# Two experts fixed as the first large items of a mixture-of-experts block, with their weights and rows taken ahead of the routing's tables

## The chip, the cores and the metric

The kernel runs on one core of a Trainium2 chip. The metric is the device time of one execution in microseconds; three executions of the kernel before took 1152.48 to 1156.72 us, with a median of 1153.77.

## What is computed

Two transformer blocks over 256 tokens of width 1024, all in fp32. The first has a pooled mixer, sparse attention, a memory cross-attention and a mixture of 32 experts. The second has two attentions and the mixture of 64 experts that the change is about. Cut to that part:

```python
scores = sigmoid(t @ w_router)                 # 256 tokens, 64 experts
sel = scores + e_bias
# of 8 groups of 8 experts the best 4 by the sum of their 2 best; then
_, eidx = top_k(sel within those groups, 8)
w = scores[eidx]; w = w / sum(w) * 2.5
gates = one_hot(eidx) * w
a = silu(t @ w_exp_gate[e]) * (t @ w_exp_up[e]) * gates[:, e]    # 1024 -> 256
routed = sum over e of a @ w_exp_down[e]                         # 256 -> 1024
out = routed + (silu(t @ w_sg) * (t @ w_su)) @ w_sd              # shared expert
```

The routing is known only when the kernel runs. An expert's weights are 3 MB: 2 MB for gate and up, 1 MB for down.

## The kernel before

**The work of the second block's experts.** After the routing, the rows of each expert are counted. Full tiles of 128 rows, and a rest of more than 64 rows, become *items*: one expert, up to 128 rows. A rest of 33 to 64 rows becomes half of a *duo*, a rest of up to 32 a quarter of a *small quad*. With the inputs used here there are 16 items, which a loop takes in 8 pairs, then 3 duos and 5 small quads. Items and duos differ in how results get back to the tokens: an item's 128 result rows of 1024 go to blocks of a DRAM buffer, `y_dram`, by an indirect store, and after the loop they are gathered by token; duos and quads are combined on PE. `y_dram` has `WHOLE` blocks of 128 rows, and all are first filled with finite values (L769), in eight DMAs that SP issues with the last eight weight loads of the block.

**Before the loop.** DVE ranks the rows of each expert, makes the tables of items (`tile_starts`, L2002–2080), and picks the rows of items 0 and 1 (`item_pick`, L2082). PE makes the tables' prefix sums and transposes (`ranked` L1003–1007, `slabs_started` L1018, `experts_turned` L1027), lists the tokens of all items (`tokens_listed`, L1037), and selects the rows of items 0 and 1 by matmuls against one-hot matrices (`rows_selected`, L1046, 32 records in the trace each; every fp32 matmul shows as two records). Rows of later items are gathered by POOL from a DRAM copy of the normed input. The shared expert's own matmuls (job `shgu`, L921) are set between the routing's steps. SP can load the first items' weights only when the list of experts stands in `item_expert`.

**The loop, one pair (items 2i and 2i+1).** Five engines follow one another by semaphores; each runs its own list in order.

- PE: gate/up of item 2i (L1195), gate/up of item 2i+1 with the transposes of item 2i's hidden values in its middle (L1216), then the two down projections (L1208).
- ACT: silu of each item (L1584), the copy of the transposed hidden values (L1590), then the two copies of results from PSUM into `ysb` (`results`, L1572–1579). `ysb` has two buffers, one per slot, so the copy of an item's results waits until the store of the item two before has landed:

```python
act.wait_ge(E("moe2_down_made"), j + 2)
if stored is not None:
    act.wait_ge(E(f"moe2_result_stored{slot}"), stored)      # 16 * i in pair i
```

- DVE: gates the hidden values (L2406), and turns gathered rows into the layout that PE reads (`take_rows`: transpose L2388, scaling L2393).
- POOL (L850–857): two sets of four indirect gathers (list copy L826, gathers L832), each of which waits for `moe2_rows_turned`, and behind them the two indirect stores of a pair (list copy L839, store L844):

```python
for s in range(2):
    pool.wait_ge(E("moe2_rows_turned"), i * 2 + s)
    pool.wait_ge(E("moe2_parts_listed"), 1)
    gather_parts(i * 2 + 2 + s, s, i + 1)
for s in range(2):
    store(i * 2 - 2 + s, s, i * 2 + s, i)
```

- SP: the weights of the pair after next, each load as soon as PE has made the product that read the buffer.

The first duo (`quad(1, …)`, L1096) waits for the last item's results to be copied out. Behind the duos the small quads follow, each with 12 MB of weights.

Of the kernel before, what the change touches and what calls it, by code (L numbers as in the profile page):

```python
# [61 lines left out]
ITEMS_LISTED = WHOLE + 2  # L62
PICK_STEPS, WEIGH_STEPS = 7, 4
LEAST_DUOS, LEAST_SMALL_QUADS = 3, 3
MAX_PAIRS = S * TAKES[2] // (SLAB + 1) // 2 + 1
# [76 lines left out]
def plan_groups():  # L142
# [49 lines left out]
    two += [("y.7.1", A), ("mla.o.0", A), ("mla.o.1", A)]  # L192
# [5 lines left out]
    two += [("rank2", V), ("shgu.0", V), ("start2", V), ("items2", V), ("shgu.1", V), ("tokens2", V), ("shT", A)]  # L198
# [30 lines left out]
def build_program(nc, A, out, dbg=None):  # L229
# [18 lines left out]
    with ctx:  # L248
# [58 lines left out]
        pairs_n = sb("pairs_n", [1, 4], I32)  # L307
# [51 lines left out]
        part_list = rw1.rearrange("p k n -> p (k n)")[:, 0:4 * (WHOLE + 2)].rearrange("p (g i) -> p g i", g=4).bitcast(U32)  # L359
# [60 lines left out]
        item_column = st[:, 392:395]  # L420
        place2 = yn.rearrange("p t n -> p (t n)")[:, 3 * P:3 * P + 2 * E2].rearrange("p (t e) -> p t e", t=2)
# [45 lines left out]
        def item_gate_up(s):  # L467
            return wring[:, 8192 + 4096 * s:8192 + 4096 * (s + 1)].rearrange("p (k n) -> p k n", k=8)

        def item_down(s):  # L470
            return wring[:, 16384 + 2048 * s:16384 + 2048 * (s + 1)].rearrange("p (k f n) -> p k f n", k=2, f=2)
# [3 lines left out]
        def _(sp):  # L475
# [43 lines left out]

            def items():  # L520
# [4 lines left out]
                def load_pair(i, again=False):  # L525
                    experts = []
                    for s in range(2):
                        k = i * 2 + s
                        if again:

                            sp.wait_ge(E("moe2_gate_up_made"), k)
                            sp.wait_ge(E("moe2_experts_listed"), 1)
                        elif s == 1:

                            load_item_down(0, experts[0])
                            sp.wait_ge(E("moe2_experts_listed"), 1)
                        experts.append(sp.value_load(item_expert[0:1, bass.ds(k, 1)], min_val=0, max_val=E2 - 1))
                        sp.dma_start(item_gate_up(s).rearrange("p k n -> p (k n)"), A["w2_pack"][bass.ds(experts[s], 1), :, 0:4096].rearrange("o p n -> p (o n)"))\
                            .then_inc(E(f"moe2_gate_up_loaded{s}"), 16)
                    for s in range(2):  # L540
                        if again:

                            sp.wait_ge(E("moe2_down_made"), i * 2 + s)
                        if again or s == 1:
                            load_item_down(s, experts[s])

                def load_item_down(s, e):
                    sp.dma_start(item_down(s).rearrange("p k f n -> p (k f n)"), A["w2_pack"][bass.ds(e, 1), :, 4096:6144].rearrange("o p n -> p (o n)"))\
                        .then_inc(E(f"moe2_down_loaded{s}"), 16)

                def load_first_lanes():

                    sp.wait_ge(E("bank_filled"), last_use("shgu"))
                    sp.wait_ge(E("moe2_experts_listed"), 1)
                    for j in range(2):
                        e = sp.value_load(item_duo[0:1, j:j + 1], min_val=0, max_val=E2 - 1)
                        load_duo(0, j, e)
                        load_duo(2, j, e)

                def load_first_halves(j):  # L560

                    sp.wait_ge(E("moe2_experts_listed"), 1)
                    e = sp.value_load(item_duo[0:1, j:j + 1], min_val=0, max_val=E2 - 1)
# [10 lines left out]
                load_pair(0)  # L574
                load_first_lanes()
                sp.wait_ge(E("xn_parts_stored"), 16)
                load_first_halves(0)
                load_pair(1, True)
                sp.wait_ge(E("bank_filled"), group_at["tokens2"][2])
                load_first_halves(1)  # L580
                load_ahead()
                with sp.Fori(2, pairs) as i:
                    load_pair(i, True)
# [83 lines left out]
            def small_quads(pairs):  # L667
# [20 lines left out]
                second = duo_experts(1)  # L688
                sp.wait_ge(E("moe2_gate_up_made"), pairs * 2)
                for j in range(2):  # L690
                    load_duo(1, j, second[j])
                small = quad_experts(duos)
                sp.wait_ge(E("moe2_gate_up_made"), pairs * 2 + 1)
                for j in (2, 3):
                    sp.dma_start(quad_w[:, 1, j, :], A["w2_pack"][bass.ds(small[j], 1), :, 2048:4096].rearrange("o p n -> p (o n)")).then_inc(E("moe2_ahead_loaded1"), 16)
                for j in range(2):
                    sp.wait_ge(E("moe2_down_made"), pairs * 2 + j)
                    sp.dma_start(quad_w[:, 2, j, :], A["w2_pack"][bass.ds(small[j], 1), :, 4096:6144].rearrange("o p n -> p (o n)")).then_inc(E("moe2_ahead_loaded2"), 16)
                sp.wait_ge(E("moe2_rows_copied"), pairs * 2 + 1)
# [3 lines left out]
                for g in (0, 2):  # L703
                    sp.wait_ge(E(freed[g]), 1)
                    for j in range(2):
                        load_duo(g, j, second[j])
# [46 lines left out]
            for n, job in enumerate(jobs[1]):  # L753
# [3 lines left out]
                elif n == 2:  # L757

                    sp.wait_ge(E("moe1_quad_gate_up_made"), quads_n)
# [2059 lines left out]
```

## Time and profile before

| what | value |
|---|---|
| median of 3 runs (range) | 1153.77 us (1152.48 to 1156.72) |
| profiled execution's span | 1149.5 us, some 4.3 us below that median |
| PE busy | 991.2 us, 86% of the span |
| DVE, ACT, POOL busy | 454.8, 205.0, 126.2 us |
| HBM read, written | 335.5 MB, 45.0 MB |
| expert loop of the second block | 793.0 to 941.5 us, 21.05 us a pair |
| duos, then small quads | from 941.5, to the end |

The profile shows one execution. Its time lies a few us below the runs' times, which hold the launch around the span as well; sums are made against the span. A row of a timeline gives the start, the duration, the engine, the line in the kernel, the operation, what it writes and reads, how many instructions are taken together (x32), and in brackets the idle time before it with the instruction or DMA that ended it. PE's granted clock is 1.00 at 2.4 GHz and 0.50 at 1.2 GHz.

### The profile page before, as it was taken

To read this page: it belongs to the slowest core of one execution; us is meant where nothing else is said; L and a number is where in the kernel's file an instruction comes from. 1 tells how busy PE (TensorE), PEld (TensorE's weight loads), DVE (VectorE), ACT (ScalarE), POOL (GpSimd) and SP (SyncE) were. 2 spreads that over 40 slices of the span, in tenths; PEclk is the share of its full clock that TensorE was granted. 3 is DMA by queue.
4 is the path that set the end of the run, shared out by engine and by line. 5 is a ranking of instruction groups with operands and counts; after the bars stand their busy time and mean duration, and the time that the engine had idled before them with its cause. 6 is when DMAs were issued, how large, how long until landed. Compare 5 with 4: busy or idle time off the path is not lost. (4 is left out here: it accounts for less than half of the span.)

```text
span 1149.5 us, 12811 instructions
## 1 busy us (share of the span) xinstructions
PE 991.2 (86%) x4469; PEld 477.6 (42%) x4469; DVE 454.8 (40%) x1043; ACT 205.0 (18%) x438; POOL 126.2 (11%) x167
## 2 busy tenths in 40 slices
PE   6999998887887777599999998797999998886777
PEld 3545543445332222144555545454444434332222
DVE  1796273234121111135836023646424425652224
ACT  2213311321111111110743212001111210000000
POOL 0000011100000000000000000014654523110000
PEclk9999998897998888989999998898999999998889
DMA  8543388989899999971799876578999999999997
GB/s 320 220 175 118 138 319 327 389 355 375 330 397 422 422 422 420 419 186 48 261 388 372 310 288 256 203 293 318 393 397 368 367 357 331 364 383 422 422 419 288
DMA packets 73829, 373.59 MB, mean 325 GB/s; under 512 B 19263, under 2 KB 21555, under 8 KB 45947
## 3 DMA queue, kind: packets, MB, share of 16 engines
q1 hardware_dynamic: 62379, 328.54, 73.1%
q0 software_dynamic: 11408, 44.50, 10.1%
q8 instruction: 25, 0.41, 0.1%
q14 instruction: 17, 0.14, 0.0%
HBM read 335.52 MB, written 44.99 MB: 331 GB/s over the span
## 5 line engine op out<-in xcount | busy, mean ns | idle before, releaser
L921 PE MATMUL bank<-wring,hT 128*128 128x512 f32 (+3 forms) x608 | 249.1, 569 | 7.8 <-DVEq L1787 3.8
L1096 PE MATMUL bank<-wring,kT 128*32 128x512 f32 x944 | 123.8, 667 | 53.1 <-DMA wring<-in_w_pack 50.5
L921 PEld LDWEIGHTS bank<-wring,hT 128*128 128x128 f32 x608 | 112.8, 198 | 132.8 <-issue 122.2
L1195 PE MATMUL bank<-wring,qT 128*128 128x512 f32 x256 | 114.4, 599 | 2.7 <-DVE qT L2362 2.7
L1096 PEld LDWEIGHTS bank<-wring,kT 128*32 128x32 f32 x944 | 31.7, 121 | 139.7 <-issue 74.6
L1046 PE MATMUL bank<-kT,x 128*128 128x128 f32 x576 | 77.9, 300 | 13.0 <-DVEq L1787 12.6
L1046 PEld LDWEIGHTS bank<-kT,x 128*128 128x128 f32 x576 | 74.7, 213 | 26.9 <-DVEq L1787 14.3
L1136 PE MATMUL bank<-yT 128*128 128x512 f32 x128 | 62.9, 617 | 21.6 <-DVE yT L2305 5.8
L1125 PE MATMUL bank<-wring,yT 128*32 128x512 f32 x512 | 63.0, 611 | 15.1 <-ACT yT L1606 10.3
L1195 PEld LDWEIGHTS bank<-wring,qT 128*128 128x128 f32 x256 | 48.4, 193 | 59.9 <-issue 56.7
L921 PE MATMUL bank<-wring,yT 128*128 128x512 f32 x160 | 70.2, 595 | 0.7 <-ACT yT L1512 0.7
L832 POOL DMA_INDIRECT PRT<-xn_parts_dram,part_now x64 | 65.7, 1027 | 28.4 <-issue 17.2
L2297 DVE TENSOR_TENSOR PRT<-bank,PRT 128x256 f32<-128x256 f32 x16 | 6.8, 425 | 139.1 <-ACT PRT L1604 137.9
L1208 PE MATMUL bank<-wring,PRT 128*128 128x512 f32 x128 | 57.6, 592 | 0.0
L888 POOL COPY kmT_vm<-tmp 128x1024 f32<-128x1024 f32 x2 | 2.1, 1039 | 472.2 <-DVEq L1787 472.2
L1604 ACT ACTIVATE PRT<-bank 128x256 f32<-128x256 f32 x16 | 6.1, 384 | 257.0 <-PE bank L1096 257.0
L1512 ACT ACTIVATE wring<-bank 128x512 f32<-128x512 f32 (+3 forms) x40 | 21.8, 563 | 155.2 <-PE bank L921 153.5
L1136 PEld LDWEIGHTS bank<-yT 128*128 128x128 f32 x128 | 21.8, 189 | 64.9 <-issue 17.9
L921 PEld LDWEIGHTS bank<-wring,yT 128*128 128x128 f32 x160 | 29.9, 190 | 39.1 <-issue 37.9
L2406 DVE TENSOR_TENSOR PRT<-bank,PRT 128x256 f32<-128x256 f32 x16 | 6.8, 425 | 85.8 <-ACT PRT L1584 77.0
L1125 PEld LDWEIGHTS bank<-wring,yT 128*32 128x32 f32 x512 | 13.6, 110 | 51.7 <-issue 30.4
L1208 PEld LDWEIGHTS bank<-wring,PRT 128*128 128x128 f32 x128 | 23.7, 190 | 26.8 <-issue 26.8
(387 smaller groups left out, 1057.4 us busy)
## 6 DMA issues: line engine op xcount, KB each, us to landing
wring<-in_w_pack SPq DMA_DIRECT2D x144, 1024.0 KB, 17.3
wring<-in_w_pack SPq DMA_DIRECT2D x76, 512.0 KB, 14.4
y_dram<-gateB SPq DMA_DIRECT2D x8, 4096.0 KB, 19.5
wring<-in_w_pack SPq DMA_DIRECT2D x16, 2048.0 KB
wring<-in_w_ada POOLq DMA_DIRECT2D x24, 1024.0 KB, 8.3
wring<-in_pack_z.0 SPq DMA_DIRECT2D x1, 2048.0 KB, 10.7
wring<-in_pack_z.2 SPq DMA_DIRECT2D x1, 2048.0 KB, 17.7
wring<-in_pack_z.3 SPq DMA_DIRECT2D x1, 2048.0 KB, 8.9
```

The source lines that it names most:

```text
L832: pool.indirect_dma_start(xg[:, slot, 256 * g:256 * (g + 1)], None, xn_parts_dram, bass.IndirectOffsetOnAxis(ap=part_now[:, slot, g:g + 1] ...
L921: mm = nc.tensor.matmul(b[:, 0:n], lhs(k, t), w[:, k, c0:c0 + n], start=(k == 0), stop=(k == nk - 1))
L1046: mm = nc.tensor.matmul(bank[:, banks[k // 4], (k % 4) * P:(k % 4 + 1) * P], x[:, t, k * P:(k + 1) * P], sel[:, t, :], start=(t == 0), sto ...
L1096: mm = nc.tensor.matmul(bank[lane[j], 0, :], xqT[:, k, lane[j]], w[:, (k % 4) * 512:(k % 4 + 1) * 512], start=(k == 0), stop=(k == KD - 1))
L1125: mm = nc.tensor.matmul(bank[lane[j], 2 + half, :], hidqT[:, f, lane[j]], quad_w[:, 2, 2 + j // 2 if duo else j, c0:c0 + 512], start=(f == ...
L1136: mm = nc.tensor.matmul(bank[:, 4 + 2 * t + half, :], mix[:, t * P:(t + 1) * P], ysq[:, half, :], start=first, stop=False, skip_group_chec ...
L1195: mm = nc.tensor.matmul(bank[:, s, :], xT[:, s, k, :], item_gate_up(s)[:, k, :], start=(k == 0), stop=(k == KD - 1))
L1208: mm = nc.tensor.matmul(bank[:, 2 + 4 * s + half, :], hidT[:, s, f, :], item_down(s)[:, half, f, :], start=(f == 0), stop=(f == 1))
L1512: drained(nc.scalar.activation(dst, src, func, scale=scale))
L1604: nc.scalar.activation(silq, bank[:, 0, 0:FF], ACT.Silu).then_inc(E(f"moe{n}_quad_silu_made"), 1)
L2297: V.tensor_tensor(hidq, bank[:, 0, FF:2 * FF], silq, ALU.mult).then_inc(E(f"moe{n}_quad_hidden_made"), 1)
L2406: V.tensor_tensor(hid[:, s, :], bank[:, s, FF:2 * FF], sil[:, s, :], ALU.mult).then_inc(E("moe2_hidden_made"), 1)
```

## The change

The two experts whose `e_bias` is highest are always the first two items, with all of their rows up to 128, whatever the routing says. Which they are is known from the bias alone (`fixed_ranked`, `fixed_listed`, beside the second attention; two small matmuls on PE spread them). So SP loads their 6 MB ahead of the routing, and their rows are picked from the ranks alone (`fixed_picked`) before the tables of items exist. Items 2 and 3 are now selected by PE as well, so POOL's first gathers are for items 4 and 5, and DVE's count of turned rows starts at 3 (`items_opened`). DVE's loop gates an item before it turns gathered rows. `y_dram` has 36 blocks instead of 64, filled in four DMAs at earlier jobs. The first duo's down weights get a buffer of their own, and two of the second duo's loads are issued before the loop. ACT's `results` and the POOL loop's stores keep their text.

```diff
-WHOLE = 64
+WHOLE = 36
+FIXED_ITEMS = 2
+Y_FILLS = 4
...
-    two += [("rank2", V), ("shgu.0", V), ("start2", V), ("items2", V), ("shgu.1", V), ("tokens2", V), ("shT", A)]
+    two += [("shgu.0", V), ("rank2", V), ("shgu.1", V), ("start2", V), ("shT", A), ("items2", V), ("tokens2", V)]
...
@@ SP, jobs of the second block
+                if job[0] == "shgu":
+                    for s in range(FIXED_ITEMS):
+                        load_fixed_gate_up(s)
                 load_job(job[0])
+                if job[0] == "wout2.0":
+                    load_fixed_downs()
...
-                if n >= len(jobs[1]) - 8:
+                if 4 <= n < 4 + Y_FILLS:
...
@@ SP, items
-                load_pair(0)
-                load_first_lanes()
                 sp.wait_ge(E("xn_parts_stored"), 16)
                 load_first_halves(0)
-                load_pair(1, True)
+                load_first_lanes()
+                load_pair(1)
                 sp.wait_ge(E("bank_filled"), group_at["tokens2"][2])
                 load_first_halves(1)
                 load_ahead()
+                for j in range(2):
+                    load_duo(1, j, duo_expert(1, j))
...
@@ POOL
                 for s in range(2):
-                    gather_parts(2 + s, s, 1)
-                pool.wait_ge(E("y_filled"), 16 * 8)
+                    gather_parts(4 + s, s, 1)
+                pool.wait_ge(E("y_filled"), 16 * Y_FILLS)
                 with pool.Fori(1, pairs) as i:
                     for s in range(2):
 
-                        pool.wait_ge(E("moe2_rows_turned"), i * 2 + s)
+                        pool.wait_ge(E("moe2_rows_turned"), i * 2 + 2 + s)
                         pool.wait_ge(E("moe2_parts_listed"), 1)
-                        gather_parts(i * 2 + 2 + s, s, i + 1)
+                        gather_parts(i * 2 + 4 + s, s, i + 1)
                     for s in range(2):
                         store(i * 2 - 2 + s, s, i * 2 + s, i)
...
@@ PE, first pair
+                def first_pair():
+
+                    select(0, (3, 4))
+                    slabs_started(2)
+                    select(1, (5, 7))
+                    shared_turned()
+                    gate_up(0, 0, lambda: experts_turned(2))
+                    copied(pe, "start2")
+                    gate_up(0, 1, lambda: hidden_turned(0, 0))
+                    copied(pe, "items2")
+                    copied(pe, "shT")
+                    down(0, 0, lambda: hidden_turned(1, 1))
+                    pe.wait_ge(E("moe2_hidden_made"), 2)
+                    select(2, (0, 1))
+                    down(0, 1, nothing)
+                    pe.wait_ge(E("moe2_rows_copied"), 3)
+                    rows_selected("moe2_picked", "moe2_quad_rows_turned", 1, (0, 1))
+                    pe.wait_ge(E("moe2_result_copied"), 2)
+                    select(3, (2, 3))
+                    tokens_listed(2)
...
@@ PE, between the routing and the items
-            b = opened("shgu.0", 1)
-            linear_steps(b, "shgu", tok(hT), 0, last=5)
+            linear("shgu.0", "shgu", tok(hT), 0)
+            b = opened("shgu.1", 1)
+            linear_steps(b, "shgu", tok(hT), 1, last=3)
             ranked(2)
-            closed(linear_steps(b, "shgu", tok(hT), 0, first=5))
-            slabs_started(2)
-            b = opened("shgu.1", 1)
-            linear_steps(b, "shgu", tok(hT), 1, last=2)
-            experts_turned(2)
-            closed(linear_steps(b, "shgu", tok(hT), 1, first=2))
-            rows_selected("moe2_item_picked", "moe2_item_rows_turned", 1, (4, 5))
+            closed(linear_steps(b, "shgu", tok(hT), 1, first=3))
...
@@ DVE, the loop
+                with dve.Fori(1, pairs) as i:
                     for s in range(2):
-                        j = i * 2 + s
-                        if not first:
-                            dve.wait_ge(E(f"moe2_rows_fetched{1 - s}"), i * 64 + 64 * s)
-                            take_rows(1 - s, j)
-                        dve.wait_ge(E("moe2_silu_made"), j + 1)
-                        if first and s == 0:
-                            dve.wait_ge(E("bank_filled"), group_at["shT"][2])
+                        dve.wait_ge(E("moe2_silu_made"), i * 2 + s + 1)
                         V.tensor_tensor(hid[:, s, :], bank[:, s, FF:2 * FF], sil[:, s, :], ALU.mult).then_inc(E("moe2_hidden_made"), 1)
+                        dve.wait_ge(E(f"moe2_rows_fetched{s}"), i * 64)
+                        take_rows(s, i * 2 + 2 + s)
+            def items_opened():
+                dve.sem_inc(E("moe2_rows_turned"), 3)
```

PE ahead of the loop, before: the first item's selection (L1046), its gate/up (L1195), the second item's selection and the token list (L1037). `kT` holds the one-hots, `x` the input's rows, `qT` the selected rows, `bank` is PSUM.

```order
L1046 MATMUL bank<-kT,x 128x128 [waits moe2_item_picked]
L1046 MATMUL bank<-kT,x 128x128 x15
L451 TENSOR_LOAD pairs_n [waits moe2_listed]
L451 ISA x2
L1195 MATMUL bank<-wring,qT 128x512 [waits moe2_gate_up_loaded0,moe2_rows_copied]
L1195 MATMUL bank<-wring,qT 128x512 x7
L1046 MATMUL bank<-kT,x 128x128 [waits moe2_item_picked]
L1046 MATMUL bank<-kT,x 128x128 x15
L1037 MATMUL bank<-PRT,tmp 128x66 [waits moe2_routed,bank_read_act]
L1037 MATMUL bank<-PRT,tmp 128x66 x7
```

And of the change, where the selections are L1078, the prefix sums L1050, gate/up L1217, the transposes of the expert list L1059:

```order
L1078 MATMUL bank<-PRT,x 128x128 [waits moe2_item_picked]
L1078 MATMUL bank<-PRT,x 128x128 x15
L1050 MATMUL bank<-lists,yn 128x65 [waits bank_read_dve,moe2_routed]
L1050 MATMUL bank<-lists,yn 128x65 x2
L1078 MATMUL bank<-PRT,x 128x128 [waits moe2_item_picked]
L1078 MATMUL bank<-PRT,x 128x128 x15
L964 MATMUL bank<-ident,PRT 128x128 [waits bank_read_dve,shared_hidden_ready]
L964 MATMUL bank<-ident,PRT 128x128 x3
L1217 MATMUL bank<-wring,qT 128x512 [waits moe2_gate_up_loaded0,moe2_rows_copied]
L1217 MATMUL bank<-wring,qT 128x512 x3
L1059 MATMUL bank<-ident,st 1x128 [waits bank_read_act,moe2_routed]
L1059 MATMUL bank<-ident,st 1x128 x2
```

Both first selections now stand ahead of the first gate/up, the prefix sums between them, the transposes of the expert list inside the first gate/up; the token list has gone behind the pair.

DVE's loop, before: `L2387` to `L2393` turn gathered rows, L2406 gates an item.

```order
L2387 ISA [waits moe2_rows_fetched1]
L2388 STREAM_TRANSPOSE yT<-PRT 128x1024 [waits moe2_rows_copied]
L2393 TENSOR_SCALAR qT<-yT,gs,modc 128x128 [waits moe2_gate_up_made,moe2_rows_turned]
L2393 TENSOR_SCALAR qT<-yT,gs,modc 128x128 x7
L2406 TENSOR_TENSOR PRT<-bank,PRT 128x256 [waits moe2_silu_made]
L2401 REGISTER_ALU
L2387 REGISTER_ALU [waits moe2_rows_fetched0]
L2388 STREAM_TRANSPOSE yT<-PRT 128x1024 [waits moe2_rows_copied]
L2393 TENSOR_SCALAR qT<-yT,gs,modc 128x128 [waits moe2_gate_up_made,moe2_rows_turned]
L2393 TENSOR_SCALAR qT<-yT,gs,modc 128x128 x7
L2406 TENSOR_TENSOR PRT<-bank,PRT 128x256 [waits moe2_silu_made]
```

And of the change, where L2526 to L2532 turn rows and L2538 gates:

```order
L2538 TENSOR_TENSOR PRT<-bank,PRT 128x256 [waits moe2_silu_made]
L2539 REGISTER_ALU
L2526 REGISTER_ALU [waits moe2_rows_fetched0]
L2527 STREAM_TRANSPOSE yT<-PRT 128x1024 [waits moe2_rows_copied]
L2532 TENSOR_SCALAR qT<-yT,gs,modc 128x128 [waits moe2_gate_up_made,moe2_rows_turned]
L2532 TENSOR_SCALAR qT<-yT,gs,modc 128x128 x7
L2538 TENSOR_TENSOR PRT<-bank,PRT 128x256 [waits moe2_silu_made]
L2526 REGISTER_ALU [waits moe2_rows_fetched1]
L2527 STREAM_TRANSPOSE yT<-PRT 128x1024 [waits moe2_rows_copied]
L2532 TENSOR_SCALAR qT<-yT,gs,modc 128x128 [waits moe2_gate_up_made,moe2_rows_turned]
L2532 TENSOR_SCALAR qT<-yT,gs,modc 128x128 x7
```

The gating of an item has come ahead of the turn of the rows gathered into the same slot; POOL's loop reads alike but for the numbers in the diff.

## Rows read from the trace of the kernel before

**Rows 1.** The page: the span, and part 1 (busy us, share of the span, instructions).
```profile
span 1149.5 us, 12811 instructions
...
PE 991.2 (86%) x4469; PEld 477.6 (42%) x4469; DVE 454.8 (40%) x1043; ACT 205.0 (18%) x438; POOL 126.2 (11%) x167
```
**Rows 2.** Busy time by stretch: us, each engine's busy time, granted clock, DMA share, GB/s.
```profile
521.00:560.00 39.00, 37.93 (x139) 21.32 (x138) 22.39 (x34) 11.35 (x31) 0.00 (x0) 1.00 0.27 92
856.15:877.20 21.05, 21.05 (x53) 9.46 (x52) 7.89 (x20) 3.72 (x9) 11.09 (x15) 1.00 0.96 358
1016.00:1125.00 109.00, 78.77 (x495) 32.14 (x494) 31.29 (x89) 3.54 (x7) 0.00 (x0) 0.91 1.01 421
```
**Rows 3.** Timeline of PE ahead of the loop: start, us, operation, idle before and releaser.
```profile
738.02 6.58 PE L1046 MATMUL bank<-kT,x 128*128 128x128 f32 x32 [4.26 <-DVEq L1787]
747.34 8.75 PE L1195 MATMUL bank<-wring,qT 128*128 128x512 f32 x16 [2.74 <-DVE qT L2362]
755.93 3.73 PE L1046 MATMUL bank<-kT,x 128*128 128x128 f32 x32
759.50 3.69 PE L1037 MATMUL bank<-PRT,tmp 128*128 128x66 f32 x32
...
763.46 3.60 PE L1195 MATMUL bank<-wring,qT 128*128 128x512 f32 x8
768.94 0.41 PE L1216 MATMUL bank<-ident,PRT 128*128 128x128 f32 x2 [1.88 <-DVE PRT L2406]
...
786.93 6.05 PE L1046 MATMUL bank<-kT,x 128*128 128x128 f32 x32 [7.05 <-DVEq L1787]
792.81 7.46 PE L1195 MATMUL bank<-wring,qT 128*128 128x512 f32 x17
```
**Rows 4.** Timeline of POOL ahead of the loop: the first gather's list copy.
```profile
767.89 0.19 POOL L826 COPY part_now<-rw 128x4 uint32<-128x4 uint32 x1 [60.86 <-DVEq L1787]
```
**Rows 5.** Timeline of DVE, one pair in mid-loop.
```profile
863.42 0.42 DVE L2406 TENSOR_TENSOR PRT<-bank,PRT 128x256 f32<-128x256 f32 x1 [9.78 <-ACT PRT L1584]
```
**Rows 6.** Timeline of POOL, the same pair: gather copies, store copy, second store.
```profile
865.17 0.26 POOL L826 COPY part_now<-rw 128x4 uint32 x1 [3.46 <-DVE yT L2388]
...
872.52 0.26 POOL L826 COPY part_now<-rw 128x4 uint32 x1 [1.22 <-DVE yT L2388]
...
878.59 0.19 POOL L839 COPY row_now<-trig 128x1 uint32 x1
...
881.75 1.01 POOL L844 DMA_INDIRECT y_dram<-PRT,row_now  x1 [0.87 <-issue]
```
**Rows 7.** Timeline of ACT, the same pair: first silu, second results.
```profile
863.01 0.38 ACT L1584 ACTIVATE PRT<-bank 128x256 f32<-128x256 f32 x1 [5.78 <-PE bank L1195]
...
877.18 1.09 ACT L1578 ACTIVATE PRT<-bank 128x512 f32<-128x512 f32 x2 [2.27 <-PE bank L1208]
```
**Rows 8.** POOL: the last gather of a quiet stretch, and the loop's first two stores.
```profile
773.03 1.00 POOL L832 DMA_INDIRECT PRT<-xn_parts_dram,part_now  x1 [0.30 <-issue]
...
804.25 1.04 POOL L844 DMA_INDIRECT y_dram<-PRT,row_now  x1 [0.90 <-issue]
...
806.35 1.00 POOL L844 DMA_INDIRECT y_dram<-PRT,row_now  x1 [0.86 <-issue]
```
**Rows 9.** DVE: the transpose that waited for that gather.
```profile
775.70 1.25 DVE L2388 STREAM_TRANSPOSE yT<-PRT 128x1024 f32<-128x1024 f32 x1 [2.04 <-DMA PRT<-xn_parts_dram,part_now]
```
**Rows 10.** ACT: the results that waited for those two stores.
```profile
810.74 1.08 ACT L1578 ACTIVATE PRT<-bank 128x512 f32<-128x512 f32 x2 [1.45 <-DMA y_dram<-PRT,row_now]
816.70 1.09 ACT L1578 ACTIVATE PRT<-bank 128x512 f32<-128x512 f32 x2 [4.88 <-DMA y_dram<-PRT,row_now]
```
**Rows 11.** POOL after the loop: the last store, and the read that waited for it.
```profile
942.67 0.98 POOL L844 DMA_INDIRECT y_dram<-PRT,row_now  x1 [0.85 <-POOL row_now L839]
952.83 1.03 POOL L869 DMA_INDIRECT PRT<-y_dram,y_rows  x1 [9.18 <-DMA y_dram<-PRT,row_now]
```
**Rows 12.** PE: the start of the first duo.
```profile
941.49 3.64 PE L1096 MATMUL bank<-wring,kT 128*32 128x512 f32 x32 [1.22 <-issue]
```

More of the change, by code:

```diff
@@ L191, in plan_groups @@
     two += [("y.6.0", A), ("y.6.1", A)] + probs("mla", 0, 4) + [("y.7.0", A)] + probs("mla", 1, 4)
-    two += [("y.7.1", A), ("mla.o.0", A), ("mla.o.1", A)]
+    two += [("y.7.1", A), ("fixed", V), ("mla.o.0", A), ("mla.o.1", A)]
     two += columns("pmla", V)
@@ L528, in load_pair @@
                         k = i * 2 + s
[L529 to L536, printed above, removed]
+                        sp.wait_ge(E("moe2_gate_up_made"), k)
+                        sp.wait_ge(E("moe2_experts_listed"), 1)
@@ L1124, in down @@
                                 c0 = 1024 * half + 512 * f
-                                mm = nc.tensor.matmul(bank[lane[j], 2 + half, :], hidqT[:, f, lane[j]],
-                                                      quad_w[:, 2, 2 + j // 2 if duo else j, c0:c0 + 512], start=(f == 0), stop=(f == 1))
+                                if duo and first:
+                                    w = duo_down[j // 2][half][:, 512 * f:512 * (f + 1)]
+                                else:
+                                    w = quad_w[:, 2, 2 + j // 2 if duo else j, c0:c0 + 512]
+                                mm = nc.tensor.matmul(bank[lane[j], 2 + half, :], hidqT[:, f, lane[j]], w, start=(f == 0), stop=(f == 1))
                         mm.then_inc(E((f"moe{n}_quad_down_made", f"moe{n}_quad_down_half")[half]), 1)
@@ new lines, in gate_up @@
+                def gate_up(i, s, middle):
+                    pe.wait_ge(E("moe2_rows_copied"), i * 2 + s + 1)
+                    pe.wait_ge(E(f"moe2_gate_up_loaded{s}"), i * 16 + 16)
+                    for k in range(KD):
+                        if k == KD // 2:
+                            middle()
+                        mm = nc.tensor.matmul(bank[:, s, :], xT[:, s, k, :], item_gate_up(s)[:, k, :], start=(k == 0), stop=(k == KD - 1))
+                    mm.then_inc(E("moe2_gate_up_made"), 1)
@@ new lines, in down @@
+                def down(i, s, middle):
+                    pe.wait_ge(E("moe2_hidden_copied"), i * 2 + s + 1)
+                    pe.wait_ge(E(f"moe2_down_loaded{s}"), i * 16 + 16)
+                    for half in range(2):
+                        if half == 1:
+                            middle()
+                        for f in range(2):
+                            mm = nc.tensor.matmul(bank[:, 2 + 4 * s + half, :], hidT[:, s, f, :],
+                                                  item_down(s)[:, half, f, :], start=(f == 0), stop=(f == 1))
+                    mm.then_inc(E("moe2_down_made"), 1)
@@ L1463, in _ @@
             y_columns(7, 1)
+            pe.wait_ge(E("fixed_ranked"), 1)
+            b = opened("fixed")
+            for s in range(FIXED_ITEMS):
+                mm = nc.tensor.matmul(b[:, s * E2:(s + 1) * E2], yn[0:E2, 0, 192 + s:193 + s].broadcast_to([E2, P]), ident[0:E2, 0:E2], start=True, stop=True)
+            closed(mm)
             outputs("mla", mla_v, HEADS, HD)
@@ L2027, in tile_starts @@
                 settled()
+                link(V.tensor_scalar(start, start, float(FIXED_ITEMS), None, ALU.add))
                 duos_all = st[:, 395:396]
@@ L2095, in item_onehots, with gated_hidden @@
+            def gated_hidden(j):
+                s = j % 2 if isinstance(j, int) else None
+                dve.wait_ge(E("moe2_silu_made"), j + 1)
+                V.tensor_tensor(hid[:, s, :], bank[:, s, FF:2 * FF], sil[:, s, :], ALU.mult).then_inc(E("moe2_hidden_made"), 1)
             def item_onehots(t):
@@ L2129, in result_rows, with lane_rows @@
                 link(V.tensor_tensor(y_rows, row, item, ALU.add))
+            def lane_rows():
+                row = st[:, 326:342].rearrange("p (t k) -> p t k", t=2)
+                link(V.tensor_scalar(row_left, row, float(P + 1 - WHOLE * P), None, ALU.add))
+                rows_left()
             def rows_left():
@@ L2391, in take_rows @@
                     blocks = x_blocks.rearrange("p (g k w) -> p k g w", g=4, k=8)
-                    for k in range(KD):
-                        ins = V.tensor_scalar(xT[:, slot, k, :].rearrange("p (g w) -> p g w", g=4), blocks[:, k], gain[:, k:k + 1], shift[:, k:k + 1], ALU.mult, ALU.add)
+                    for k_ in range(KD):
+                        ins = V.tensor_scalar(xT[:, slot, k_, :].rearrange("p (g w) -> p g w", g=4), blocks[:, k_], gain[:, k_:k_ + 1], shift[:, k_:k_ + 1], ALU.mult, ALU.add)
```

286 lines of the change are left out of this document (168 added, 118 removed).

## The prediction

> **What bounds the kernel now.** I read the page's first part, then busy time by stretch, then the timelines of single engines around the second block's expert loop, where the diff works. The profiled execution has a span of 1149.5 us, and PE is busy 86% of it [rows 1]. The median of the three runs shown is 1153.77, 4.3 us above that span; I make the sum against the span and add the 4.3 at the end. By stretch [rows 2] the limits differ. A pair in mid-loop, 856.15 to 877.20, takes 21.05 us, PE is busy for all of it at a granted clock of 1.00, and the DMA share is 0.96: PE sets the pace, with the DMA engines close behind. From 1016 to 1125 the DMA share is 1.01 at 421 GB/s and PE is busy 78.77 of 109 us: there the small quads' weights set the pace. So time won or lost ahead of the duos moves the end about one for one, and a lighter PE in the tail would not. The reader is to see one thing more: ahead of the loop, PE waits, and runs slowly after waiting [rows 3].
>
> **The path into the loop gets shorter.** Today the first selection cannot start before the item table is made, and the idle times on PE there are 4.26, 2.74, 1.88 and 7.05 us [rows 3], 15.93 in sum. Three groups after an idle run slowly: a selection takes 6.58 and 6.05 us where the same 32 records take 3.73, and the first gate/up takes 8.75 where two stretches of 8 records at 3.60 make 7.20 [rows 3]; that is 2.85 + 2.32 + 1.55 = 6.72. In the changed order the first two selections hang on ranks alone, the weights are there, and the table is made beside gate/up work, so all of these go: 22.65 us. What comes in: two more selections (items 2 and 3) at 3.73, 7.46 together, and one wait, since DVE now picks items 2 and 3 before it gates item 1; I price it by the nearest idle of this kind, the 1.88 that PE waited for DVE's gating. Net 22.65 - 7.46 - 1.88 = 13.3: the loop starts near 792.81 - 13.3 = 779.5. If nothing else bound, the kernel would gain that.
>
> **The loop gets a new ring of waits.** This is the term that decides. Let hid(j) be the moment at which DVE gates item j. Today, mid-loop, hid of a pair's first item at 863.42 [rows 5] is followed by POOL's two sets of four gathers, whose list copies start at 865.17 and 872.52, and by two stores, the copy at 878.59 and the second store's issue at 881.75 [rows 6]. Those stores carry the very pair that hid began; ACT needs them landed only for the next pair's second results, at 877.18 + 21.05 = 898.23 [rows 7], 16.5 us after the issue. In the changed kernel hid(2i) releases the same eight gathers, for items 2i+4 and 2i+5, but POOL's loop, whose gathers moved on by a pair while its stores did not, has the stores of the pair before behind them, items 2i-2 and 2i-1. ACT needs those landed to copy out items 2i and 2i+1, since there are two result buffers. ACT runs its list in order, and silu of item 2i+2, and so hid(2i+2), stands behind those copies. So a ring closes: hid(2i), eight gathers, two stores, the second landing, results, silu, hid(2i+2).
>
> Its length: 881.75 - 863.42 = 18.33 from hid to the second store, less the 1.22 that POOL waited for DVE's transpose [rows 6]. When PE is the one that waits, item 2i+1 is gated within about 5 us of item 2i, and its transpose is done before the first four gathers are, so that idle closes: 17.11. Then the landing L, one results copy of 1.09, and 0.41 from silu to hid (863.01 to 863.42) [rows 5, 7]: 18.61 + L. PE needs 21.05 a pair, so the ring sets the pace from **L = 2.44** on.
>
> The first turn: POOL's first list copy stands at 767.89 [rows 4], 4.70 behind the end of the token list on PE (759.50 + 3.69 [rows 3]). The list now ends as the loop starts, so POOL starts at 784.2. Four sets of gathers at 872.52 to 878.59, that is 6.07 each, and the two stores' 3.16 bring the second store to 811.6, and hid(4) to 813.1 + L. Five further turns give hid(14) = 906.2 + 6L, and the last results, for which the first duo waits, come at 906.2 + 6L + 17.1 + L + 1.2 = 924.4 + 7L. Today the duo starts at 941.49 [rows 12]. The change is therefore **7L - 17.1**.
>
> **What L is.** No row shows these stores under the new spacing, so I bound it. Below: a gather, issued at 773.03 in a quiet stretch, released DVE's transpose at 775.70 [rows 8, 9]: 2.67. Above: the loop's first two stores were issued at 804.25 and 806.35, and ACT's copies that waited for them began at 810.74 and 816.70 [rows 8, 10]: 6.49 and 10.35; behind the loop the last store at 942.67 released POOL's read at 952.83 [rows 11]: 10.16. The long ones stand among weight loads with the DMA share near 1; the ring stretches the pair, so the same weights leave the DMA engines some room. I take the middle of 2.67 and 6.49, **4.58**. The ends 2.67 and 10.35 give +1.6 and +55.4.
>
> The Trainium skill (DMA: Bandwidth & Descriptors, Anatomy of one DMA) fits a POOL-issued transfer as 2.0 us plus its bytes over 436 GB/s, 3.2 us as an estimate for a store of 512 KB; by it alone the change would be 7 x 3.2 - 17.1 = +5.3. The trace speaks against it as a price here: both loop stores took more than twice as long. The same page (SWDGE vs HWDGE vs iDMA) says that an engine takes turns between the queues that feed it, which would fit longer landings beside loads.
>
> **The rest.** (a) Behind the ring's last turn PE has waited, and a slow clock on the first duo is priced like the selection after a wait, 6.05 - 3.73 = 2.3 [rows 3]; I add it, with 0 as the other end. The pair's own slower stretches hide in the ring, which leaves PE idle. (b) The fixed experts' 6 MB move to where earlier jobs run and the fills have left; the two gate/up loads stand before the shared expert's load on SP, whose weights PE needs only after the routing: nothing. (c) The fills shrink from 33.6 to 18.9 MB and move into a stretch whose DMA share is 0.27 [rows 2]; nothing; with that cover gone, one of the four, 4.7 MB at 421 GB/s, would make a job up to 11 us late. (d) The second duo's 2 MB are loaded before the loop rather than at its end. At 421 GB/s they are worth up to 5 us to a tail that is DMA-bound, if the duos were already behind; PE runs the duos almost without waiting for weights, so I take 0 and keep -5 as an end. (e) The ranking of the biases and its two small matmuls lie under attention work: nothing.
>
> Sum: 7 x 4.58 = 32.1, less 17.1, plus 2.3: **+17.3**; 1149.5 + 17.3 + 4.3 = 1171.1. A measurement of this kernel can tell about 0.5%, 5.8 us, from no change.
>
> **Rivals.** First, *the ring does not bind*: the stores land within 2.44 us of issue, as the quiet gather nearly did, and the early start stays. If the ring's first turn is early enough too, all 13.3 us stay: 1140.5. At L = 2.0 the first turn alone binds: hid(4) at 815.1 against 821.3 today (863.42 less two pairs), so -6.2 and 1147.6. For it speaks that the landing needs to be only a little shorter than the quiet row; against it, every landing beside loads took 6 us or more. Chance 0.16. Second, *the two cancel*: L of 2.67 to 3.1 gives +1.6 to +4.6, 1155 to 1158, and up to 1160.7 with (a). For it speaks the room that a longer pair leaves for transfers; against it, that PE's gate/up of the next pair releases 2 MB loads just as the stores go out. Chance 0.14. The fit of the Trainium skill named above (DMA: Bandwidth & Descriptors, Anatomy of one DMA) would come out next to this rival. Third, *the queues stay as full as today*: L from 6.49 to 10.35 gives, with (a), +30.6 to +57.7, 1184 to 1211. Chance 0.14. Fourth, *the change does not do what it says*: if a fixed expert had few rows, a pair would be added at 21.05. Today's loop has eight pairs, and by the reference's routing on these inputs both experts take 114 rows or more and would be large anyway, so I give it 0.02.
>
> **The numbers.** Mine, L from 3.1 to 6.4, has 0.54: 1161 to 1184. With the third and fourth, slower by over 0.5% is 0.70; the second gives 0.14 within; the first 0.16 faster. To hold eight in ten, the range goes from 1147, which cuts most of the case without a ring, to 1192, L = 7.6, which cuts the fullest queues.
>
> **What would show it.** Right: the loop starts near 780; the loop's pairs take 22 to 25 us; ACT's results wait for the store's DMA in every pair, and DVE's gating for ACT's silu behind them; PE idles some us a pair before the transposes of the gated item; the duo starts near 956. Wrong: pairs of 21.05 with PE full (first rival), or a loop start far from 780 (my path into the loop). A longer tail with an unchanged duo start would make (d) or the weights the cause.

## The result and the profile after

The changed kernel takes 1186.7 us (median of five runs) against 1153.77 before. Four of the runs lie between 1183.05 and 1195.84; the fifth, 2628.04, was disturbed as a whole and is left out of the ratio, which is 1.0294, with a 95% interval of 1.0267 to 1.0322. It is slower by 33 us, where I had forecast 17. The profiled execution, span 1194.0 us, is the longest of those four runs; 44.5 us above the span before.

The path into the loop, answering to [rows 3] (timeline of PE, columns as there; L1078 is a selection, L1217 gate/up, L1069 the token list):

```profile
731.55 3.73 PE L1078 MATMUL bank<-PRT,x 128*128 128x128 f32 x32
...
736.03 3.84 PE L1078 MATMUL bank<-PRT,x 128*128 128x128 f32 x32
...
740.14 3.60 PE L1217 MATMUL bank<-wring,qT 128*128 128x512 f32 x8
...
758.50 0.44 PE L1276 MATMUL bank<-ident,PRT 128*128 128x128 f32 x2 [1.59 <-DVE PRT L2234]
...
775.17 3.66 PE L1069 MATMUL bank<-PRT,tmp 128*128 128x40 f32 x32
779.09 10.56 PE L1217 MATMUL bank<-wring,qT 128*128 128x512 f32 x24 [0.26 <-issue]
```

The waits of 4.26, 2.74 and 7.05 us are gone, the selections run at 3.7 to 3.8 us each, the one new wait is 1.59, and the loop starts at 779.09. It started at 792.81.

Then one turn in mid-loop. ACT (silu is L1642, the results L1636), POOL's second store, DVE's gating and PE:

```profile
889.71 1.00 POOL L876 DMA_INDIRECT y_dram<-PRT,row_now  x1 [0.87 <-issue]
```

```profile
894.40 1.08 ACT L1636 ACTIVATE PRT<-bank 128x512 f32<-128x512 f32 x2 [15.00 <-DMA y_dram<-PRT,row_now]
899.99 1.08 ACT L1636 ACTIVATE PRT<-bank 128x512 f32<-128x512 f32 x2 [4.51 <-DMA y_dram<-PRT,row_now]
900.96 0.39 ACT L1642 ACTIVATE PRT<-bank 128x256 f32<-128x256 f32 x1
```

```profile
872.70 0.42 DVE L2538 TENSOR_TENSOR PRT<-bank,PRT 128x256 f32<-128x256 f32 x1 [14.70 <-ACT PRT L1642]
...
901.39 0.42 DVE L2538 TENSOR_TENSOR PRT<-bank,PRT 128x256 f32<-128x256 f32 x1 [20.13 <-ACT PRT L1642]
```

```profile
901.87 0.69 PE L1276 MATMUL bank<-ident,PRT 128*128 128x128 f32 x2 [7.43 <-DVE PRT L2538]
```

Read in order, this is the ring: DVE gates at 872.70, the second store leaves at 889.71, 17.01 us later (17.11 forecast); ACT's second results wait for it until 899.99, silu follows at 900.96, DVE gates at 901.39, and PE has waited 7.43 us. The turn is 28.69 us, and 10.28 of it is one store's landing. In the kernel before ACT's results waited for PE at this place [rows 7].

Three of the turns and the tail, by stretch (columns as in [rows 2]):

```profile
849.40:872.70 23.30, 21.26 (x52) 9.38 (x52) 7.66 (x21) 3.60 (x9) 10.98 (x14) 1.00 0.87 341
872.70:901.40 28.70, 21.26 (x52) 9.38 (x52) 7.66 (x21) 3.60 (x8) 10.97 (x14) 0.92 0.82 320
901.40:928.20 26.80, 23.68 (x52) 10.42 (x52) 7.77 (x20) 3.49 (x8) 11.04 (x14) 0.90 0.71 267
...
1056.00:1169.00 113.00, 84.33 (x532) 34.98 (x528) 35.00 (x93) 3.92 (x8) 2.35 (x3) 0.92 1.01 419
```

PE has the work of a 21 us pair in turns of 23 to 29 us. In the tail the DMA engines move 419 GB/s, as before (421). The first duo starts at 981.20 and not at 941.49 [rows 12]:

```profile
981.20 5.65 PE L1128 MATMUL bank<-wring,kT 128*32 128x512 f32 x32 [13.96 <-ACT PRT L1636]
```

It waits for the last results, and runs its first matmuls slowly: 5.65 us at a granted clock of 0.64, where they took 3.64 at 1.00.

### The profile page after: what moved, and what is told of

It is laid out like the page before. It is cut to its first block and busy times, and to the rows that moved or that the text cites. A ratio compares the mean times of both kernels' runs of the same rounds, so it can differ in the third digit from the quotient of the medians.

```text
span 1194.0 us, 13008 instructions
## 1 busy us (share of the span) xinstructions
PE 1004.5 (84%) x4537; PEld 482.5 (40%) x4537; DVE 461.5 (39%) x1079; ACT 203.8 (17%) x438; POOL 124.6 (10%) x167
## 5 line engine op out<-in xcount | busy, mean ns | idle before, releaser
L1217 PE MATMUL bank<-wring,qT 128*128 128x512 f32 x256 | 117.8, 614 | 0.3 <-issue 0.3
L1161 PE MATMUL bank<-wring,yT 128*32 128x512 f32 x480 | 62.0, 637 | 14.7 <-ACT yT L1665 10.3
L1217 PEld LDWEIGHTS bank<-wring,qT 128*128 128x128 f32 x256 | 50.0, 199 | 59.6 <-issue 59.6
L1078 PEld LDWEIGHTS bank<-kT,x 128*128 128x128 f32 x512 | 62.2, 202 | 14.6 <-issue 11.2
L1078 PE MATMUL bank<-kT,x 128*128 128x128 f32 x512 | 65.3, 289 | 1.9 <-DVEq L1846 1.3
L2538 DVE TENSOR_TENSOR PRT<-bank,PRT 128x256 f32<-128x256 f32 x14 | 5.9, 424 | 114.0 <-ACT PRT L1642 114.0
L1636 ACT ACTIVATE PRT<-bank 128x512 f32<-128x512 f32 x32 | 17.2, 597 | 126.7 <-DMA y_dram<-PRT,row_now 119.5
L1276 PE MATMUL bank<-ident,PRT 128*128 128x128 f32 x32 | 7.6, 323 | 33.6 <-DVE PRT L2538 32.0
```

The costliest lines, as they stand in the source:

```text
L1078: mm = nc.tensor.matmul(bank[:, banks[k // 4], (k % 4) * P:(k % 4 + 1) * P], x[:, t, k * P:(k + 1) * P], sel[:, t, :], start=(t == 0), sto ...
L1161: mm = nc.tensor.matmul(bank[lane[j], 2 + half, :], hidqT[:, f, lane[j]], w, start=(f == 0), stop=(f == 1))
L1217: mm = nc.tensor.matmul(bank[:, s, :], xT[:, s, k, :], item_gate_up(s)[:, k, :], start=(k == 0), stop=(k == KD - 1))
L1276: tr = nc.tensor.transpose(bank[:, 4 + s, f * P:(f + 1) * P], hid[:, s, f * P:(f + 1) * P], ident[:])
L1636: ins = nc.scalar.activation(ysb[:, slot, half * 512:(half + 1) * 512], bank[:, 2 + 4 * slot + half, :], ACT.Copy)
```

## The experiments

Theory: the loop lengthens because POOL's stores stand behind gathers that the pair after releases, so that ACT's results, and all behind them, wait for the landings. Rivals: DVE's new order or the selections make the pairs long; or the early start is lost again in the tail.

**1. Stores first.** In POOL's loop the two stores move ahead of the gathers.

```diff
 with pool.Fori(1, pairs) as i:
+    for s in range(2):
+        store(i * 2 - 2 + s, s, i * 2 + s, i)
     for s in range(2):
         pool.wait_ge(E("moe2_rows_turned"), i * 2 + 2 + s)
         pool.wait_ge(E("moe2_parts_listed"), 1)
         gather_parts(i * 2 + 4 + s, s, i + 1)
-    for s in range(2):
-        store(i * 2 - 2 + s, s, i * 2 + s, i)
```

Expected: 

> The changed kernel with one edit: in POOL's loop the two stores of the pair before stand ahead of the eight gathers instead of behind them. DVE, PE, ACT, SP, fills and weights are as in the change. Ring theory: the stores leave as soon as the results are copied, land some 10 us before the next pair's results need them, and the loop is PE's again: pairs of 21.05 us, loop start near 779, first duo near 928, 13.3 us below the kernel before, so 1140 us (1136 to 1145). Rival 1, the order of DVE's loop or the selections and lists themselves make the pairs long and the landings only show it: pairs stay at 24 to 28 us, 1175 to 1190. Rival 2, the early start is lost again where the weights set the pace: pairs of 21.05 but a time within 0.5% of 1153.8.

Measured: 1143.7 us, ratio to the kernel before 0.9911 (0.9891 to 0.9932). ACT in the first turns and in mid-loop:

```profile
806.68 1.08 ACT L1636 ACTIVATE PRT<-bank 128x512 f32<-128x512 f32 x2 [10.19 <-DMA y_dram<-PRT,row_now]
810.28 1.09 ACT L1636 ACTIVATE PRT<-bank 128x512 f32<-128x512 f32 x2 [2.51 <-DMA y_dram<-PRT,row_now]
811.25 0.39 ACT L1642 ACTIVATE PRT<-bank 128x256 f32<-128x256 f32 x1
...
842.24 1.09 ACT L1636 ACTIVATE PRT<-bank 128x512 f32<-128x512 f32 x2 [1.42 <-PE bank L1228]
845.59 1.08 ACT L1636 ACTIVATE PRT<-bank 128x512 f32<-128x512 f32 x2 [2.27 <-PE bank L1228]
852.46 0.38 ACT L1642 ACTIVATE PRT<-bank 128x256 f32<-128x256 f32 x1 [5.78 <-PE bank L1217]
...
873.50 0.38 ACT L1642 ACTIVATE PRT<-bank 128x256 f32<-128x256 f32 x1 [5.78 <-PE bank L1217]
```

From the third turn on ACT waits for PE again, and silu comes every 21.04 us. One move in one engine's list turns 33 us of loss into a gain of 10 to 12; both rivals fall. The gain is not the whole 13.3 us: the first turn's stores, issued at 794.00 and 796.20, let ACT's copies start only at 806.68 and 810.28, and that turn, from silu to silu, is 25.56 us long.

**2. Each pair's stores behind its own gathers**, the order of the kernel before:

```diff
 pool.wait_ge(E("y_filled"), 16 * Y_FILLS)
+for s in range(2):
+    store(s, s, 2 + s, 1)
 with pool.Fori(1, pairs) as i:
...
-        store(i * 2 - 2 + s, s, i * 2 + s, i)
-for s in range(2):
-    store(pairs * 2 - 2 + s, s, pairs * 2 + s, pairs)
+        store(i * 2 + s, s, i * 2 + 2 + s, i + 1)
```

Expected: 

> The changed kernel with the stores of a pair behind the gathers that this pair's own gating releases, as in the kernel before: items 0 and 1 are stored ahead of the loop, items 2i and 2i+1 at the end of turn i. Ring theory: a store has 16 us to land before the next pair's results, so pairs of 21.05 us and the same 1140 us as with the stores first (within 3 us). Only POOL's own end moves. Rival 1: 1175 to 1190. Rival 2: within 0.5% of 1153.8.

Measured: 1144.51 us, 0.9922 (0.9896 to 0.9948), the same as the first within its interval. Which of the two orders is taken does not matter; that the stores don't hang on the next pair's gating does.

**3. The ring alone.** The kernel before, with its stores moved one pair back in POOL's list (counts of the semaphores shifted to match):

```diff
-with pool.Fori(1, pairs) as i:
+def gather_pair(i):
...
+gather_pair(1)
+with pool.Fori(2, pairs) as i:
+    gather_pair(i)
     for s in range(2):
-        store(i * 2 - 2 + s, s, i * 2 + s, i)
+        store(i * 2 - 4 + s, s, i * 2 + s, i)
...
```

Expected: 

> The kernel before with the ring alone: its stores are moved one pair back in POOL's list, behind the gathers of the pair after; nothing else of the change is in it. Ring theory: the first turn ends near 820 + L, five further turns take 18.6 + L each, so the duo comes 6L - 13.6 later; with L of 7.5 to 8, as the trace of the change shows on average, +31 to +35 us: 1180 to 1192. Rival 1 (DVE's order, the selections) and rival 2 say that the ring does nothing by itself: within 0.5% of 1153.8.

Measured: 1181.61 us, 1.0250 (1.0218 to 1.0283). Its ACT in mid-loop:

```profile
881.09 1.08 ACT L1586 ACTIVATE PRT<-bank 128x512 f32<-128x512 f32 x2 [13.90 <-DMA y_dram<-PRT,row_now]
882.39 1.08 ACT L1586 ACTIVATE PRT<-bank 128x512 f32<-128x512 f32 x2 [0.22 <-DMA y_dram<-PRT,row_now]
883.36 0.39 ACT L1592 ACTIVATE PRT<-bank 128x256 f32<-128x256 f32 x1
...
908.78 0.39 ACT L1592 ACTIVATE PRT<-bank 128x256 f32<-128x256 f32 x1
```

Nothing else of the change is in it, and the kernel slows by 2.5%, with a turn of 25.42 us in these rows. So the ring is enough by itself, as the first experiment showed that it is needed.

**4. Light loads.** The question left is the size of L. L is the time from the issue of a pair's second store to ACT's second results; I call it the landing. Here the changed kernel keeps its ring and its waits, and from the third pair on each item loads only an eighth of its weights' bytes.

```diff
-        load_item_gate_up(s, experts[s])
+        load_item_gate_up(s, experts[s], 512 if light else 4096)
...
-        load_item_down(s, experts[s])
+        load_item_down(s, experts[s], 256 if light else 2048)
```

Expected: 

> The changed kernel, but from the third pair on each item loads only an eighth of its gate/up and down weights, so the products use old numbers; all waits and the POOL loop are as in the change. If the landings are long because the stores share the DMA engines with weight loads: L falls to 2.7 to 3.5 us, turns to 21 to 22 us from the third pair on, and the duo starts some 25 to 30 us earlier than in the change, 1155 to 1165 us. If a store of this kind lands after 7 to 10 us whatever runs beside it: turns of 25 to 28 us, 1180 to 1190 us.

Measured: 1165.56 us in one run, just above the range. The first five landings are 3.31 to 3.39 us (855.83 to 859.15 here), the turns between them 21.75 to 21.77; the last two, when the duos' whole loads are under way, 3.67 and 6.53:

```profile
855.83 1.01 POOL L876 DMA_INDIRECT y_dram<-PRT,row_now  x1 [0.87 <-issue]
```

```profile
857.03 1.08 ACT L1636 ACTIVATE PRT<-bank 128x512 f32<-128x512 f32 x2 [11.54 <-DMA y_dram<-PRT,row_now]
859.15 1.08 ACT L1636 ACTIVATE PRT<-bank 128x512 f32<-128x512 f32 x2 [1.03 <-DMA y_dram<-PRT,row_now]
```

So long landings are due to the weights beside the stores, and with L known the ring's length checks: 21.77 - 3.32 = 18.45, forecast 18.61. The duo's start checks too: the forecast's 924.4 plus the seven landings, 26.9 in sum, is 951.3, and it starts at 950.87. By its fit, the Trainium skill (DMA: Bandwidth & Descriptors, Anatomy of one DMA) gives 3.2 us for such a store as an estimate; with little beside it, the trace agrees.

**5. One load held.** From the third pair on, SP issues a pair's first 2 MB load only when silu, behind the results, is made.

```diff
-sp.wait_ge(E("moe2_gate_up_made"), k)
+if held and s == 0:
+    sp.wait_ge(E("moe2_silu_made"), i * 2 - 1)
+else:
+    sp.wait_ge(E("moe2_gate_up_made"), k)
```

Expected: 

> The changed kernel with its ring, but from the third pair on SP holds the first 2 MB gate/up load of a pair until ACT has made the silu that stands behind the results, so this load is issued after the two stores have landed and not 2 us behind them. If the landings are long because this very load is issued just behind the stores: L falls from 7.6 on average to 3.5 to 5, turns to 22 to 24 us, and the time to 1158 to 1170 us. If the weights as a whole, their share of the DMA engines over the turn, set L: turns stay at 25 to 28 us, 1178 to 1190 us. If holding the load makes PE wait for weights, PE's timeline names the weight DMA as what it waited for, and the turns are over 25 us with short landings.

Measured: 1186.26 us, 1.0284 (1.0264 to 1.0303): no gain. Five landings in mid-loop are 5.75 to 7.28 us, and in four of them no weight load is issued; but the queues aren't empty. The DMA queues' own view from one second store's issue to ACT's second results (packets, MB, share of the 16 engines; issues with KB and us to landing):

```profile
q1 hardware_dynamic: 156, 1.06, 41.5%
q0 software_dynamic: 354, 0.82, 33.0%
issues: line engine op xcount, KB each, median us to landing
y_dram<-PRT,row_now POOLq DMA_INDIRECT x1, 6.3
```

1.06 MB of loads that were issued earlier (q1), the pair's down loads, go beside the stores (q0). The load that I had suspected is not the cause by itself; but without it no landing of this trace is above 7.28 us, where the change's profile, of its longest run, has 9.93 and 10.28 beside such a load.

**6 and 7. Which loads.** The light loads again, once for the down weights alone, once for gate/up alone (each is one half of the edit of experiment 4).

Expected, light downs: 

> The changed kernel, but from the third pair on each item loads an eighth of its down weights only (the products use old numbers); gate/up loads are whole. Holding one gate/up load took little off the landings, and by the trace the 1 MB down loads were then beside the stores. If it is the down loads that are in the queues when the stores leave: from the third pair on landings of 3.3 to 5 us, turns of 22 to 23.5 us, and the first duo some 15 us or more earlier than in the change, near 960. If the stores wait for whatever is queued: landings of 5 to 7 us still, turns of 24 to 26 us.

Expected, light gate/ups: 

> The changed kernel, but from the third pair on each item loads an eighth of its gate/up weights only; down loads are whole. If the down loads are what stands beside the stores: landings of 5 to 7 us, turns of 24 to 26 us. If the gate/up load that PE releases behind the stores is: landings of 3.3 to 5 us and turns of 22 to 23.5 us. If whatever is queued counts, this removes two thirds of the bytes and landings come near those with all loads light, 3.3 to 4.5 us, shorter than with light down loads.

Measured: light downs, a first landing of 8.70 us, then 3.32 to 3.33 four times over, with turns of 21.73 to 21.79 between them, and 3.68; light gate/ups, 3.68 to 4.90 and turns of 22.1 to 23.3, though this removes twice the bytes. The last landing, beside the duos' loads, is 7.26 and 7.21. The DMA view during one landing, light downs first (862.12 to 865.44, and 879.64 to 884.28):

```profile
q0 software_dynamic: 235, 0.55, 41.6%
issues: line engine op xcount, KB each, median us to landing
wring<-in_w_pack SPq DMA_DIRECT2D x1, 2048.0 KB, 7.7
y_dram<-PRT,row_now POOLq DMA_INDIRECT x1, 3.2
```

```profile
q0 software_dynamic: 285, 0.80, 42.9%
q1 hardware_dynamic: 152, 0.37, 24.6%
issues: line engine op xcount, KB each, median us to landing
wring<-in_w_pack SPq DMA_DIRECT2D x1, 256.0 KB, 3.2
y_dram<-PRT,row_now POOLq DMA_INDIRECT x1, 4.3
```

Either half takes most of the long landings away, so by the two expectations each would be the cause. The views say how that can be. In the first no load moves beside the store: the 2 MB load is issued at 865.20, some 0.1 us before the store has landed. In the second the down load that was issued 5.4 us ahead of the store is still being moved. And a 2 MB load alone lengthens a landing once it is moved beside the store. In the first turn of light downs one is issued at 811.79, 1.2 us ahead of the second store, with no down load left; from 813.01 to 821.71, the landing of 8.70, the queues' view shows

```profile
q1 hardware_dynamic: 144, 2.10, 65.1%
q0 software_dynamic: 241, 0.78, 24.7%
```

So neither kind of load is the cause by itself: what counts is what the queue moves beside the store. With both whole, the downs stand behind gate/up loads in the queue and are moved later, into the stores, and can hold a store until the next 2 MB load is moved beside it as well. That last step is read from the traces (the change's longest landing is shown below) and not tried by itself. The times, 1172.61 and 1168.63 us, are of single runs.

**8. The second duo's loads late.** On top of the stores first, `load_duo(1, …)` moves back from ahead of the loop to its end.

Expected: 

> The kernel with the stores first, and the second duo's two gate/up loads (2 MB) back at the loop's end, where the kernel before had them. If loading them ahead wins nothing, as the prediction took it: 1143.7 within 3 us, or a few us less, since the first turn's stores, which landed after 12.7 and 14.1 us in full queues, get 2 MB less beside them (up to 4.5 us, the delay of the first turn). If the tail had gained from them: up to 5 us more.

Measured: 1143.14 us, 0.9926 (0.9900 to 0.9951): nothing, as forecast in (d).

**9. The fills late.** On top of the stores first, the four fills go with the last four jobs:

```diff
-if 4 <= n < 4 + Y_FILLS:
+if n >= len(jobs[1]) - Y_FILLS:
...
```

Expected: 

> The kernel with the stores first, and the four fills of the result blocks issued with the last four jobs ahead of the experts rather than with the fifth to the eighth. The prediction held the place of the fills to be free, as they run beside attention work: 1143.7 within 3 us. If it was their move that made room for the fixed experts' weights and for the shared expert's: 3 to 11 us more, and PE waits for a weight DMA between 634 and 740 us.

Measured: 1153.3 us, 0.9993 (0.9979 to 1.0007), 0.8% or 9 us more than with the fills early. PE waits for weights ahead of the experts, twice:

```profile
683.66 7.11 PE L953 MATMUL bank<-wring,hT 128*128 128x512 f32 x16 [1.56 <-DMA wring<-in_pack_wout2.1]
...
723.14 12.64 PE L953 MATMUL bank<-wring,hT 128*128 128x512 f32 x22 [6.88 <-DMA wring<-in_pack_shgu]
```

The kernel before, with late fills and no fixed experts' loads, has no such wait there, and neither has the change, with these loads and early fills. So moving the fills costs nothing, but it pays for the fixed experts' loads: without it, the two together push the shared expert's weights past their use, and the whole gain is gone.

**10. The first stores ahead of the first gathers**, on the second experiment's kernel.

Expected: 

> The kernel with each pair's stores behind its own gathers, but with the stores of items 0 and 1 ahead of POOL's first gathers instead of behind them. There the first turn waited for landings of 12 us or more behind 2 to 5 us; issued some 12 us earlier, they should be in before ACT needs them, so 2 to 5 us less than 1144.5 us, unless the gathers of items 4 and 5, now 3 us later, become what PE waits for: then no gain, and DVE's transposes wait for the gather DMA.

Measured: 1149.94 us, 0.9959 (0.9946 to 0.9971), some 4 us worse than the second by the ratios, whose intervals just touch. The wait changes its place:

```profile
802.69 1.25 DVE L2527 STREAM_TRANSPOSE yT<-PRT 128x1024 f32<-128x1024 f32 x1 [11.68 <-DMA PRT<-xn_parts_dram,part_now]
806.03 0.41 DVE L2538 TENSOR_TENSOR PRT<-bank,PRT 128x256 f32<-128x256 f32 x1
```

```profile
806.50 0.69 PE L1276 MATMUL bank<-ident,PRT 128*128 128x128 f32 x2 [7.56 <-DVE PRT L2538]
```

The stores are in time, and the gathers behind them late: DVE turns item 4's rows before it gates item 3, so PE waits 7.56 us. In the profiled execution the loop also starts 3.6 us later than in the second's (783.00 against 779.43), where the edit does nothing, so not all of the loss need be this wait. The first experiment's kernel has the lowest ratio that was run, 10 to 12 us below the kernel before; the second's and the eighth's can't be told from it.

## Why the prediction was right, and where its size was off

- *The path into the loop.* Forecast 779.5, measured 779.09; the new wait 1.88, measured 1.59. Right.
- *The ring.* Its place, its order and its length without the landing (18.61; the turns less their landings are 18.4 to 19.6) are right. POOL's start, 784.2, is 783.03, and the first turn's second store, 811.6, is 813.39.
- *L was mis-sized: "I take the middle of 2.67 and 6.49, 4.58".* The seven landings of the second store, from its issue to ACT's second results, are 9.93, 6.05, 4.84, 10.28, 7.27, 7.53 and 8.49, on average 7.77, and 7 x (7.77 - 4.58) = 22.3 us. The reason that I gave, that a longer pair leaves the engines room, holds on average, a DMA share of 0.71 to 0.87 in the turns above. But the stores leave at one moment of each turn, when loads are still queued; from 889.71 to 899.99 the queues' view shows

```profile
q1 hardware_dynamic: 232, 2.68, 67.7%
q0 software_dynamic: 356, 0.96, 24.3%
issues: line engine op xcount, KB each, median us to landing
wring<-in_w_pack SPq DMA_DIRECT2D x1, 2048.0 KB, 9.9
y_dram<-PRT,row_now POOLq DMA_INDIRECT x1, 10.2
```

  with the engines 92% busy, and two thirds of them on weights. From 894.40 on, 25 packets are left in the software queue, and they take until 899.99 beside 1.87 MB of weights, nearly all of the 2 MB load that was issued 2.3 us behind the store:

```profile
q1 hardware_dynamic: 128, 1.87, 82.5%
q0 software_dynamic: 25, 0.04, 1.9%
```

  I had named this load in the second rival, and not let it set the size. The two rows of the kernel before that had both a loop store and weight loads, 6.49 and 10.35, were the ones to price by; 2.67 was a gather in a quiet stretch.
- *(a), the clock.* Forecast 2.3, measured 5.65 - 3.64 = 2.0 on the first duo. From the duo's start to the end the trace has 4.8 us more than before (212.8 against 208.0), so 2.8 lie elsewhere in the tail; their cause was not looked for. The first experiment, without the ring, has 209.1 there.
- *Sum.* 1149.5 + 17.3 = 1166.8 for the span; + 22.3 for L; + 2.4, by which the duo is later than 924.4 + 7 x 7.77; + 2.5 in the tail beyond (a): 1194.0. The median run lies 9 us below the profiled one; landings of some 6.5 us would do that (an estimate: 7.77 - 9/7), though no trace of it was looked at.
- *The chances.* My own case, L from 3.1 to 6.4, ended at 1184. The 1186.7 lie in the third rival's band, the queues as full as before, which had 0.14; the forecast range holds them because it went on to 1192. So the ring was right, and that the size still fell into the range owes something to luck. Of the signs, the loop's start came (near 780); the pairs took 23 to 29 us and not 22 to 25, and the duo started at 981.20 and not near 956.
- *(c) and (d).* Nothing, as forecast. That (b) costs nothing rested on the fills having left; experiment 9 shows what that is worth, 9 us.
- *First rival.* Its 1140.5 is nearly what the change gives without the ring, 1143.7; the landings of the first turn keep the rest.

## What to carry to other kernels

When a prefetch moves ahead by a stage in an in-order queue, look at what stands behind it in that queue: here the stores did not move along, and a two-buffer output that had 16 us of slack closed a ring through POOL, a DMA, ACT and DVE. Price such a ring by the engine list's fixed part plus the landing as it is at that moment of the turn; a mean share of the DMA engines says little about one moment. And edits that cost nothing one by one can be each other's cover, as the fills were for the early weights.

## What was not expected of the hardware

- A 512 KB indirect store landed in 3.3 us with light loads (experiment 4) and in 4.8 to 10.3 us beside whole weight loads (the change). In its longest landing the software queue got 24.3% of the engines' time, the hardware queue 67.7%.
- When a 2 MB load was issued decided what it did to the store. Issued 3.1 us behind it, just ahead of its landing, it left the landing at 3.32 us; issued 1.2 us ahead of it, with nothing else queued, it made it 8.70 (both light downs). In the change's longest landing the last 25 packets took 5.6 us beside such a load.
- The four runs of the change named above spread over 12.8 us, the first three of the kernel before over 4.2. That the ring does this is not shown: experiment 5, with the ring, spreads over 3.6, and experiment 8, without it, over 8.3.
